# Loading expert weights as pairs of ring slots, with neighbouring matrix rows on one partition

**Profiler page.** How to read it: one execution, slowest core, us unless ns; L and a number is a source line. 1 busy time by engine, 2 the same in 40 slices (tenths; PEclk the granted TensorE clock), 3 DMA queues, 4 the chain that set the end, 5 groups by cost and what they waited for, 6 DMA issues and landing times.

```text
span 1178.2 us, 14705 instructions
## 1 busy us (share of the span) xinstructions
PE 1121.2 (95%) x5784; PEld 546.1 (46%) x5784; DVE 268.1 (23%) x560; ACT 199.5 (17%) x382; POOL 48.2 (4%) x74
## 2 busy tenths in 40 slices
PE   8999999999999999999999989999999898999896
PEld 7988998533333334343333333333343333333332
DVE  4367457411111112121111121111120111111112
ACT  5455555200000001010000000000000000000002
POOL 2043003100000000000000000000000000000000
PEclk9899999899999999999999979999999999999998
DMA  9972455399999999999999999999999999999994
GB/s 328 387 269 97 173 184 179 115 382 418 417 417 417 418 417 417 418 418 417 417 418 418 417 416 417 417 417 417 418 418 418 418 417 418 418 418 418 418 418 189
DMA packets 87395, 436.77 MB, mean 371 GB/s; under 512 B 8288, under 2 KB 8288, under 8 KB 54560
## 3 DMA queue, kind: packets, MB, share of 16 engines
q1 hardware_dynamic: 86896, 434.72, 91.6%
q0 software_dynamic: 464, 1.58, 0.4%
HBM read 435.22 MB, written 1.05 MB: 370 GB/s over the span
## 4 chain that ended last, share of the span: by engine, by line
PE 58%; SPq 28%; DMA 5%; DVE 4%; issue 3%; ACT 2%; POOL 0%; DVEq 0%; ACTq 0%
PE ps L1256 21%; SPq L429 14%; SPq L427 13%; PE ps L1273 11%; PE ps L1081 10%; DMA ring<-in_w_gate_up 4%; PE ps L1242 3%; PE ps L1262 2%; PE ps L1073 2%; PE ps L1229 2%; ACT act_T L721 1%; PE ps L1294 1%; PE ps L1176 1%; PE ps L1091 1%; DVE act_sb L978 1%
## 5 line engine op out<-in xcount | busy, mean ns | idle before, releaser
L1256 PE MATMUL ps<-ring,xsT 128*64 128x512 f32 x2048 | 460.3, 597 | 13.2 <-DMA ring<-in_w_gate_up 10.6
L1256 PEld LDWEIGHTS ps<-ring,xsT 128*64 128x64 f32 x2048 | 144.4, 137 | 308.4 <-issue 264.7
L1273 PE MATMUL ps<-ring,act_T 128*64 128x512 f32 x1024 | 226.8, 595 | 22.2 <-ACT act_T L721 22.2
L1273 PEld LDWEIGHTS ps<-ring,act_T 128*64 128x64 f32 x1024 | 71.3, 137 | 157.2 <-issue 135.2
L972 DVE TENSOR_SCALAR glu<-ps 128x512 f32<-128x512 f32 x32 | 22.1, 692 | 477.5 <-PE ps L1256 477.5
L718 ACT ACTIVATE sig<-glu 128x512 f32<-128x512 f32 x32 | 20.2, 630 | 535.8 <-DVE glu L972 535.8
L1081 PE MATMUL ps<-hT,w_high 128*128 128x256 f32 x576 | 108.3, 290 | 0.4 <-DVEq L816 0.4
L771 DVE TENSOR_TENSOR w_low<-ring,w_high 128x512 fp32r<-128x512 f32 x111 | 78.5, 712 | 67.6 <-ACT w_high L593 67.2
L1081 PEld LDWEIGHTS ps<-hT,w_high 128*128 128x128 f32 x576 | 91.6, 196 | 2.3 <-issue 1.1
L981 DVE COPY ys<-ps 64x512 f32<-64x512 f32 x32 | 22.2, 694 | 308.5 <-PE ps L1273 308.5
L1081 PE MATMUL ps<-hT,w_low 128*128 128x256 f32 x288 | 82.4, 286 | 0.0
(11 more groups left out here) (233 smaller groups left out, 612.1 us busy)
## 6 DMA issues: line engine op xcount, KB each, us to landing
ring<-in_w_gate_up SPq DMA_DIRECT2D x256, 1024.0 KB, 20.6
ring<-in_w_down SPq DMA_DIRECT2D x128, 1024.0 KB, 24.8
ring<-in_w_in SPq DMA_DIRECT2D x20, 1024.0 KB, 14.3
ring<-in_w_out SPq DMA_DIRECT2D x4, 1024.0 KB, 4.8
ring<-in_w_conv_o SPq DMA_DIRECT2D x2, 1024.0 KB, 13.9
ring<-in_w_attn_o SPq DMA_DIRECT2D x2, 1024.0 KB, 9.0
x_res<-in_x SPq DMA_DIRECT2D x2, 512.0 KB, 3.8
out<-h_tok SPq DMA_DIRECT2D x4, 256.0 KB, 2.1
```

Source lines behind the costliest of these rows:

```text
L1256: ins = pe.matmul(bank[lo:lo + 64, :], xsT[parity][:, k, stationary], ring[:, u % NSLOT, 512 * g:512 * g + 512], start=(k == 0), stop=(k = ...
L1273: ins = pe.matmul(ps[7][64 * half:64 * half + 64, :], act_T[:, lo:lo + 64], w[:, 512 * half:512 * half + 512], start=(k == 0), stop=(k == ...
```

**Starting point.**

- runs, median (lowest, highest): 1174.44 us (1174.0, 1176.78)
- span of the profiled execution: 1178.2 us
- TensorE busy: 1121.2 us (95%)
- VectorE, ScalarE, GpSimd busy: 268.1, 199.5, 48.2 us
- moved by DMA: 436.77 MB
- expert part: first `gate_up` to last `down`: 228.1 to 1164.8 us

**Reference program.**

```python
logits = h @ w_router + b_router
top_val, top_idx = lax.top_k(logits, 4); gates = softmax(top_val)
# for the tokens of expert e:
gu = xb @ w_gate_up[e] + b_gate_up[e]          # (1024) x (1024, 2048)
x_glu, x_lin = split(gu, 2)                    # clamped at 7
act = (x_glu * sigmoid(1.702 * x_glu)) * (x_lin + 1)
y = act @ w_down[e] + b_down[e]                # (1024) x (1024, 1024)
```

**Modification.** Two slots in a row become one transfer of 2 MB (`UNITS`), so that a partition receives 16 KB at once: two neighbouring rows of `w_gate_up` (row `256i + 2p + j` on partition p) or four of `w_down` (row `512q + 4p + j`). SyncE issues 6 transfers a task in place of 12, and waits ahead of each until the second of its two slots is free. TensorE waits once for two k of `gate_up` and once for four k of `down`, on the first slot's semaphore. `gather` takes every second column of `h_tok` (a stride of 8 bytes) and the transposes every fourth of `act_sb` (a stride of 16 bytes), so that the contraction is over the same rows. Products, their number and the shape of every instruction of the engines stay.

```diff
+UNITS = [(0, 2), (2, 2), (4, 2), (6, 2), (8, 2), (10, 2)]
+BODY_STARTS = [(MIXER_USES + TASK_USES * j + first) % NSLOT for j in range(TPB) for first, _ in UNITS]
...
-        gu_k = w_gate_up.rearrange("e (k p) n -> e p k n", p=P)
-        dn_k = w_down.rearrange("e (k p) n -> e p k n", p=P)
+        gu_rows = UNITS[0][1]
+        gu_k = w_gate_up.rearrange("e (i p j) n -> e i p (j n)", p=P, j=gu_rows)
+        dn_k = w_down.rearrange("e (q p j) n -> e q p (j n)", p=P, j=4)
...
+        def unit_in_ring(first, width):
+
+            s = first % NSLOT
+            return ring[:, s:s + width, :].rearrange("p s n -> p (s n)")
+
+        def loads_before(j, first):
+
+            s = (MIXER_USES + TASK_USES * j + first) % NSLOT
+            done = sum(u % NSLOT == s for u in range(MIXER_USES))
+            in_body = BODY_STARTS[:len(UNITS) * j + [f for f, _ in UNITS].index(first)]
+            return s, done + in_body.count(s), BODY_STARTS.count(s)
...
-                for i in range(TASK_USES):
-                    u = MIXER_USES + TASK_USES * j + i
-                    wait_for_slot(it, j, i)
-                    if i < 8:
-                        sp.dma_start(ring[:, u % NSLOT, :], gu_k[e, :, i, :]).then_inc(slot_loaded[u % NSLOT], 16)
-                    else:
-                        sp.dma_start(in_slot(u, 2), dn_k[e, :, 2 * (i - 8):2 * (i - 8) + 2, :])\
-                          .then_inc(slot_loaded[u % NSLOT], 16)
+                for first, width in UNITS:
+                    u = MIXER_USES + TASK_USES * j + first
+                    wait_for_slot(it, j, first + width - 1)
+                    source = gu_k[e, first // gu_rows] if first < 8 else dn_k[e, (first - 8) // 2]
+                    sp.dma_start(unit_in_ring(u, width), source).then_inc(slot_loaded[u % NSLOT], 16)
...
                 for k in range(4):
-                    c = P * (4 * half + k)
+                    i, j = divmod(4 * half + k, gu_rows)
                     for t in range(NT):
-                        ins = pe.matmul(bank[:, P * k:P * k + P], h_tok[:, t, c:c + P], pick[:, t, :],
+                        rows = h_tok[:, t, :].rearrange("p (i c j) -> p i j c", c=P, j=gu_rows)[:, i, j, :]
+                        ins = pe.matmul(bank[:, P * k:P * k + P], rows, pick[:, t, :],
...
-                    pe.wait_ge(slot_loaded[u % NSLOT], it * (16 * TPB * TASK_USES // NSLOT) + 16 * (u // NSLOT + 1))
+                    if k % gu_rows == 0:
+                        s, earlier, each_body = loads_before(j, k)
+                        pe.wait_ge(slot_loaded[s], it * (16 * each_body) + 16 * (earlier + 1))
...
-                    if k % 2 == 0:
-                        pe.wait_ge(slot_loaded[u % NSLOT], it * (16 * TPB * TASK_USES // NSLOT) + 16 * (u // NSLOT + 1))
+                    if k % 4 == 0:
+                        s, earlier, each_body = loads_before(j, 8 + k // 2)
+                        pe.wait_ge(slot_loaded[s], it * (16 * each_body) + 16 * (earlier + 1))
...
-                        ins = pe.transpose(ps[7][:, P * c:P * c + P], act_sb[:, P * c:P * c + P], ident[:, :])
+                        column = act_sb[:, :].rearrange("p (c j) -> p j c", j=4)[:, c, :]
+                        ins = pe.transpose(ps[7][:, P * c:P * c + P], column, ident[:, :])
```

**Predicted.** TensorE was taken as the bound, with 17.5 us of waits where DMA set the pace. Forecast: 1174.4 - 17.5 (waits gone) + 5.0 (strided transposes) = 1161.9 us, range 1155.5 to 1174.

**Effect.** Faster: a run takes 1.2% less time than it did.

| | before | after |
|---|---|---|
| runs, median (lowest, highest) | 1174.96 us (1174.0, 1176.78) | 1162.03 us (1160.81, 1162.52) |
| ratio, 95% interval | | 0.9883 [0.9867, 0.9900] |
| span of the profiled execution (its own time) | 1178.2 us | 1160.1 us (1161.83) |
| TensorE busy | 1121.2 us | 1116.0 us |

The change makes the kernel 12.9 us faster, against a forecast of 1161.9 us.

A forecast was written before the change was run, and what follows sets the result against it.

The forecast's parts named there:

- The cap: In the expert tasks TensorE loses 17.5 us to late weights; a faster DMA can bring that and no more.
- The rate: On the DMA engines, a line through three row lengths gives 612 ns for 16 KB, 428.4 GB/s.
- The cost of pairs: In the ring, SyncE's issue comes 1.8 us later and TensorE's wait for weights 1.7 us earlier.
- The transposes: Strided loads of `act_sb` each take 88 ns more: 0.11 (b = 0) and 0.20 (b = 1), 5.0 us in all.
- gather: Loads of `h_tok` with a stride of 8 bytes: nothing taken, upper bound 1.41 us a task.
- The slower rival: The strides of `gather` are not free, 16 x 88 ns a task, so the kernel takes 1207.0 us; chance 0.13.

The follow-up runs named there:

- lite pair: The kernels before and after the change, both without the eight bias products of `gate_up` a task: 1175.4 and 1154.8 us.
- pairs_old_order: The changed kernel with the matrix rows of before and unstrided TensorE reads, still in transfers of 2 MB: 1177.7 us, ratio 1.0005 to the kernel before.
- lite_after: The changed kernel without the eight bias products of `gate_up` a task: 1154.8 us, ratio 0.9816 to the kernel before.
- quads: The changed kernel with `w_gate_up` in transfers of 4 MB, rows of 32 KB and a 16-byte stride in `gather`: 1216.7 us, ratio 1.0343 to the kernel before.

**Why the prediction came out, point by point.**

- **The cap.** "A faster DMA can bring 17.5 us and no more" held: the waits are gone, and between the first and the last `gather` the kernel gains 17.5 less 3.6 for the strides. The lite pair shows that the cap was real: the same change is worth 20.6 us without it.
- **The rate.** A straight line through rows of 2, 4 and 8 KB gave 428.4 GB/s for 16 KB; 428 to 429 in the windows, 428.5 from the pairs of `lite_after`. 16 KB go as one packet, as the counts show (43361 - 18720 = 24,641 packets of 8 KB or more): 24,576 packets replace 65,536.
- **The cost of pairs: sized too high.** 3.5 us expected (1.8 and 1.7). `pairs_old_order` has 3.3 us more of waits, but 1.7 of these belong to its shorter bookkeeping block; the pairs cost 1.7 there and 2.8 in the lite pair. It did not change the forecast, since all waits go either way.
- **The transposes: mis-sized.** The step that failed is "Occupying 59 + 88 = 147 ns, a load would set a pace of 147 in place of 110". The load grew by 65 ns and not 88, which is near; but the pace went to 117 only. Of 0.155 us a task and 5.0 in all, 0.065 and 2.1 us came: 0.03 in place of 0.11 for b = 0, 0.09 in place of 0.20 for b = 1. Taking the load's extra as occupying the path is what was wrong: of the 65 ns of the loads behind the first one only 7 show in the pace. The first load's extra counts where the prediction put it, for b = 1.
- **`gather`: mis-sized the other way.** I took nothing for the stride of 8 bytes; it costs 5 ns a load, 0.10 a gather, 1.6 us in all.
- The two errors cancel: 5.0 was forecast for the strides, 2.1 + 1.6 = 3.7 came. The median's fall of 12.9 us lies between the forecast 12.5 and the 13.9 that the loop shows. That the forecast lies 0.1 us from the median is therefore in part luck, the more so as it started from 1174.4 us and the kernel before then had 1175.0.
- **The slower rival** did not happen at 8 bytes, and is real at 16: `quads` is 3.4% slower than the kernel before. Of the two sentences on the page "SBUF — State Buffer" of the Trainium skill (section on Door 1), the one that asks for two hits in each line of 16 bytes agrees with the three strides measured in `gather` (191 ns at 4 bytes, 196 at 8, 328 at 16); the one by which a stride of four fp32 costs nothing does not: 141 to 206 ns, and 191 to 328. The measurement decides.
- **Missed altogether:** the short packets that go with each transfer, 16 of them (3072 in all).

**What to carry to other kernels.**

When a stage is held by the rate of the DMA engines, measure that rate by the length of the contiguous piece per partition: in this kernel three lengths were in the trace already, and a line through them gave the next one within 0.1%. Going from 1 to 2 MB a transfer gave nothing with the old rows. Before counting the gain, find how long the engine that consumes really waits (here from the period of a recurring instruction, not from the sum of waits), since that is the cap; then ask what the new layout does to the stationary operands, as a stride of 16 bytes more than doubled the columns' part of a weight load here, and where loads set the pace (`quads`) it cost 3.2 us a pair, 50 us in all, nearly three times what the faster DMA could bring.

**What the runs showed of the hardware that was not expected.**

- A stride of 8 bytes in a float32 weight load costs 5 ns in 191, one of 16 bytes 137; the step lies between them. How much of it shows depends on what sets the pace: nearly all in `gather` (1.95 us for 16 loads, 122 ns each), a tenth in the transposes.
- The bookkeeping block between the two loops and the stretch ahead of them vary from execution to execution, with TensorE's granted clock. In the profiles other than those of `quads` and the lite pair the block takes 40.4 to 40.5 us from `gather` to `gather` at a clock of 0.88 and 42.1 to 42.2 at 0.84 (668 to 712 us). In those that differ by 0.1 us at most ahead of the loop, the first start lies at 238.7 and 239.4 us with 0.99 over the first 238 us, and at 241.7 to 243.8 with 0.96 to 0.97. These 1 to 5 us are the scatter in which differences of two or three us between kernels disappear, and the reason why the size of the strides is read from periods of the timeline here.
